# Down products of the second feed-forward sublayer, chunks 0 to 7, as pairs of 64-row half-array products

## The edit

In the second feed-forward sublayer (f == 1) the down products of chunks 0 to 7 no longer use all 128 rows of the array at once. Each of the 24 products becomes two: one of rows 0 to 63 and one of rows 64 to 127, of the same 512 columns. The two that stand next to each other in program order write different banks: the upper half works on bank i % 4 and the lower on bank (i + 2) % 4, and over four groups each half visits all four banks. Two new semaphores, counted by TensorE and waited on by TensorE, keep one half from a bank until the other half's group of two groups earlier on that bank is complete. `rows` stays in use in the other feed-forward sublayers.

```diff
--- before.py
+++ after.py
@@ -268,6 +268,7 @@
         f_step, f_exp, f_ln, cum_ready, cum_out, decay_in, decay_ready = (
             sem("f_step"), sem("f_exp"), sem("f_ln"), sem("cum_ready"), sem("cum_out"), sem("decay_in"), sem("decay_ready"))
         stored = sem("stored")
+        upper_done, lower_done = sem("upper_done"), sem("lower_done")
 
 
         STAGE0 = {"nsa": 0, "fox": H}
@@ -1527,6 +1528,31 @@
                         last = row_products(slot, left, k, t, first and k == 0)
                 last.then_inc(unit_done, 1)
 
+            def half_array_rows(u, left, first, call):
+
+
+                pe.wait_ge(w_lo, u + 1)
+                wh, wl = wrows(u % RING)
+                for k in range(2):
+                    high, low = left(k)
+                    for i in range(4):
+                        group = 8 * call + 4 * k + i
+                        for p, (l, w) in enumerate(((high, wh), (high, wl), (low, wh))):
+                            for half_ in range(2):
+                                if p == 0 and half_ and group >= 2:
+                                    pe.wait_ge(upper_done, group - 1)
+                                if p == 0 and not half_ and 4 * k + i >= 2:
+                                    pe.wait_ge(lower_done, 7 * call + 4 * k + i - 1)
+                                elif p == 0 and not half_ and call:
+                                    pe.wait_ge(unit_done, u - 2)
+                                t, b = divmod((i + 2 * half_) % 4, 2)
+                                side = slice(64 * half_, 64 * half_ + 64)
+                                last = mm(ps[:, YB + 2 * t + b, :], l[side, t * P:(t + 1) * P], w[side, k, 512 * b:512 * b + 512],
+                                          first and k == 0 and i < 2 and p == 0, False)
+                                if p == 2 and not (half_ and k == 1 and i == 3):
+                                    last.then_inc(lower_done if half_ else upper_done, 1)
+                last.then_inc(unit_done, 1)
+
             def last_rows(u, left, t, between=None):
 
 
@@ -1661,7 +1687,10 @@
                         pe.wait_ge(pre_evac, 1)
                     pe.wait_ge(hlo_ready, NCH * f + c - 1)
                     u = down_unit(u0, c - 2)
-                    rows(u, u % RING, left_of(c - 2), c == 2)
+                    if f == 1:
+                        half_array_rows(u, left_of(c - 2), c == 2, c - 2)
+                    else:
+                        rows(u, u % RING, left_of(c - 2), c == 2)
                 for j in range(2):
                     pe.wait_ge(prod_ready, NCH * f + NCH - 2 + j)
                     twin_features(gate_unit(u0, NCH - 1) + j, chunk_bank(NCH - 1 + j))
```

## The program it belongs to

```python
def swiglu(x, w_gate, w_up, w_down):            # x 256 x 1024, hidden width 2816
    return (jax.nn.silu(x @ w_gate) * (x @ w_up)) @ w_down

for i in range(2):
    y = swiglu(rms_norm(h, g[0]), ffn_w_gate[i, 0], ffn_w_up[i, 0], ffn_w_down[i, 0])
    h = h + 0.5 * rms_norm(y, g[1])
    ...                                         # token mixer
    y = swiglu(rms_norm(h, g[4]), ffn_w_gate[i, 1], ffn_w_up[i, 1], ffn_w_down[i, 1])
    h = h + 0.5 * rms_norm(y, g[5])
```

## Where the time went without the edit

| | |
|---|---|
| median of 3 runs (lowest to highest) | 996.98 us (996.24 to 997.06) |
| span of the profiled execution | 994.7 us |
| TensorE products (PE): busy, instructions | 984.4 us (99%), 5047 |
| TensorE stationary loads (PEld) | 814.3 us (82%), 5047 |
| VectorE, ScalarE, GpSimd busy | 78%, 49%, 12% |
| the chain that ended last, by engine | PE 97%, ACT 1%, DMA 1% |

### Profiler output for the unedited kernel

The page is one execution under the profiler, slowest core; times in us unless marked ns, Lnnn a source line. Parts: engine busy times, 40 slices in busy tenths (PEclk is TensorE's granted clock), DMA queues, the critical chain, the costliest instruction groups (busy, mean ns, idle before and its releaser), DMA issues.

```text
span 994.7 us, 13105 instructions
## 1 busy us (share of the span) xinstructions
PE 984.4 (99%) x5047; PEld 814.3 (82%) x5047; DVE 774.1 (78%) x1336; ACT 484.0 (49%) x640; POOL 116.8 (12%) x215
## 2 busy tenths in 40 slices
PE   8999999999999999999999999999999999999997
PEld 7788888898777888888888888888888788888886
DVE  5997878756796799878778988787568778988784
ACT  5443344645675553434463434346457654434342
POOL 1000000222372300000030000001103330000000
PEclk9999999999999999999999999999999999999999
DMA  8767779367403366557725555592494346565651
GB/s 253 263 220 255 238 258 301 110 189 226 157 2 127 128 221 202 191 191 240 268 100 196 189 193 200 184 336 85 142 296 162 132 138 203 181 209 178 203 188 67
DMA packets 139478, 189.51 MB, mean 191 GB/s; under 512 B 8498, under 2 KB 121495, under 8 KB 139416
## 3 DMA queue, kind: packets, MB, share of 16 engines
q1 hardware_dynamic: 134790, 172.83, 52.9%
q0 software_dynamic: 4480, 15.77, 4.7%
q10 hardware_dynamic: 146, 0.07, 0.0%
HBM read 185.99 MB, written 1.09 MB: 188 GB/s over the span
## 4 chain that ended last, share of the span: by engine, by line
PE 97%; ACT 1%; DMA 1%; DVE 0%; POOL 0%; issue 0%; SPq 0%; DVEq 0%; POOLq 0%; ACTq 0%
PE ps L1334 95%; PE ps L1770 1%; PE ps L1581 1%; DMA raw<-in_ffn_w_gate 1%; ACT work L719 0%; POOL work L494 0%; DVE late L1086 0%; PE ps L1879 0%; ACT xhl L620 0%; ACT whi L588 0%; DVE work L1067 0%; DVE res L913 0%; DVEq L129 0%; ACT pairs L774 0%; POOLq L129 0%
## 5 line engine op out<-in xcount | busy, mean ns | idle before, releaser
L1334 PE MATMUL ps<-whi,xhl 128*128 128x512 f32 (+1 forms) x1664 | 387.6, 378 | 0.7 <-ACT xhl L620 0.7
L580 ACT ACTIVATE whi<-raw 128x2048 fp32r<-128x2048 f32 x145 | 277.6, 1914 | 219.1 <-DMA raw<-in_ffn_w_up 104.5
L872 DVE TENSOR_TENSOR wlo<-raw,whi 128x2048 fp32r<-128x2048 f32 x140 | 318.3, 2292 | 53.3 <-ACT whi L580 52.2
L1334 PEld LDWEIGHTS ps<-whi,xhl 128*128 128x128 f32 x1664 | 299.7, 188 | 60.2 <-issue 3.0
L1334 PE MATMUL ps<-wlo,xhl 128*128 128x512 f32 (+1 forms) x800 | 204.8, 385 | 0.0
L973 DVE STREAM_TRANSPOSE work<-work 32x128 f32<-32x128 f32 x640 | 193.8, 303 | 9.3
L1334 PEld LDWEIGHTS ps<-wlo,xhl 128*128 128x128 f32 x800 | 148.5, 188 | 29.5
L1334 PE MATMUL ps<-whi,hhi 128*128 128x512 f32 x320 | 124.5, 389 | 0.0
L1334 PE MATMUL ps<-wlo,hhi 128*128 128x512 f32 x320 | 124.5, 389 | 0.0
L1334 PE MATMUL ps<-whi,hlo 128*128 128x512 f32 x320 | 124.5, 389 | 0.0
L1334 PE MATMUL ps<-xhl,whi 128*128 128x512 f32 (+1 forms) x416 | 93.3, 376 | 0.0
(11 more groups left out here) (177 smaller groups left out, 703.2 us busy)
## 6 DMA issues: line engine op xcount, KB each, us to landing
raw<-in_ffn_w_down SPq DMA_DIRECT2D x44, 1024.0 KB, 4.9
raw<-in_ffn_w_gate SPq DMA_DIRECT2D x65, 512.0 KB, 3.7
raw<-in_ffn_w_up SPq DMA_DIRECT2D x65, 512.0 KB, 4.7
raw<-in_fox_w_in SPq DMA_DIRECT2D x9, 1024.0 KB, 5.4
raw<-in_ffn_w_gate SPq DMA_DIRECT2D x7, 1024.0 KB, 5.2
raw<-in_ffn_w_up SPq DMA_DIRECT2D x7, 1024.0 KB, 5.3
raw<-in_nsa_w_in SPq DMA_DIRECT2D x7, 1024.0 KB, 5.3
big<-in_nsa_cmp_w POOLq DMA_DIRECT2D x8, 512.0 KB, 6.6
```

What stands on the lines that cost most here:

```text
L580: nc.scalar.activation(whi[:, u % RING, :], raw_of(u), ACT.Copy).then_inc(w_hi, 1)
L872: nc.vector.tensor_tensor(wlo[:, u % RING, :], raw_of(u), whi[:, u % RING, :].bitcast(F32), ALU.subtract).then_inc(w_lo, 1)
L1334: return nc.tensor.matmul(out_, l, r, start=start, stop=stop)
```

## Timing with the edit

The kernel needs nearly the same time, 0.44% more.

| | before | after |
|---|---|---|
| median (lowest to highest), 4 runs each | 996.75 us (996.24 to 997.06) | 1001.39 us (1000.28 to 1001.97) |
| ratio to before, 95% interval | | 1.0044 (1.0031 to 1.0056) |
| span of the profiled execution | 994.7 us | 999.9 us |

The change makes the kernel slower by 3.1 to 5.6 us. The totals of the page after: TensorE products are busy all the time still, and their count has grown by 192, one new record for every product that was cut in two.

A forecast was written before the change was run, and what follows sets the result against it. The prediction took TensorE to bound the kernel, busy for all 145.00 us of the sublayer's stretch. Pairs at 0 to 2.5 us more and waits rarely stopping the stream summed to about +1 us: 998 us, range 995 to 1008.

The forecast's parts named there:

- Do the halves run at once?: Down products of chunks 0 to 7: two half products overlap, so a pair takes 0.225 to 0.24 us.
- the rate of the 64-row score products: Score products in alternating array halves: 16 records took 1.58 us; one after another their 3072 columns would need 2.9 us.
- the rival of no overlap: Down products: fp32r halves do not overlap, 192 more steps of 0.23 us, about 1040 us; slower in all had chance 0.41.
- The price of a pair: Each of 192 pairs in the down products costs 0 to 13 ns over a full product, 0 to 2.5 us more.
- The waits: Semaphore waits between halves: three pairs between, about 0.7 us, exceed a product's 389 ns, so they should rarely stop the stream.
- The sum of about +1 us: Whole kernel: pairs at 0 to 2.5 us more, waits rarely stopping the stream; 998 us predicted, chance of same 0.47.
- waits that break the stream: Rival: waits break TensorE's stream in each of 64 groups by 100 ns, giving 1003 us; slower in all had chance 0.41.

## Afterwards

### Why the prediction was right in its range and too low in its sum

**The cause.** The kernel became 4.6 us slower, and 3.9 us of that are there because TensorE now changes between 128-row and 64-row products 16 times, twice in each of eight chunks, and each change costs 0.25 us: from one chunk's down product to the next it is 16.32 us before and 16.81 us after, 0.49 us more for two changes. At a change the first load of the new row count starts only with its own product, where loads otherwise start one step ahead, under the product before; the loads stand idle for 0.35 us there. Runs show the cause from both sides. With half of the pairs and the same 16 changes the kernel lost about as much (1001.12 against 997.42 us for the kernel before on that chip); with the same products ordered for 32 changes it took 1004.42 us; with pairs in the gate and up products of chunks 2 to 9 too, so that only the two changes at the ends of that stretch remain, it took 997.26 us, ratio 0.9998 (0.9989 to 1.0006), though it had three times the pairs.

**Do the halves run at once?** The prediction said yes, from the rate of the 64-row score products, and put the rival of no overlap at 1040 us. Right: the record of a pair is as long as that of one full product (0.39 us), and the next pair starts one full product's step later, 0.227 us (a chunk of 16.32 us over its 72 products or pairs).

**The price of a pair.** It was put at 0 to 13 ns over a full product, 0 to 2.5 us in all. It is zero: with pairs throughout, a chunk takes 16.32 us, as before.

**The waits.** Each half waits for the other's work of two groups earlier on the same bank, and these waits were held to be covered by the three pairs between. Right: with the rotation over the banks and all new waits and counts left out the kernel still took 1001.56 us.

**The step that failed.** The sum of about +1 us (998 us) went by the steady rate of pairs and had no term for the borders of a run of pairs. The term left out is 16 changes of 0.25 us, 3.9 us; it makes up most of the 4.6 us measured, and lies inside the 3.1 to 5.6 us of the interval. The rivals were all prices of pairs or waits, none of a change. That 1001.39 us lies inside the range of 995 to 1008 us is luck: by the sum's own 0 to 2.5 us the kernel would have ended at 997 to 999.5 us, and the one rival that was priced inside the room above that, waits that break the stream (1003 us), cost nothing.

The sign of it stood in the trace of the kernel before. The loads for the 64-row score products in the rows that were quoted began with an idle time of 0.17 us whose releaser was "issue", behind 128-row products, and at each of the seven steps back from 64-row loads to 128-row loads there is an idle time of 0.33 us, as in this piece of the loads' timeline:

```profile
253.43 0.52 PEld L1334 LDWEIGHTS ps<-kvN,qT 64*128 64x128 f32 x8
254.28 3.52 PEld L1334 LDWEIGHTS ps<-xhl,whi 128*128 128x128 f32 x16 [0.33 <-issue]
```

The prediction read the count and the rate of the score products and not the bracket. The bracket alone proves nothing, for at 292.15 us loads without a change of form have one of 0.20 us. But an idle time put down to "issue" on an engine whose instructions are already in the program is a question to ask, not a blank.

The Trainium skill, "TensorEngine Tiling (Array Packing)", section Key Properties, says: "Changing tiling mode (not just tile) drains the TensorE", that is, lets it run empty. The traces agree as far as they show it: at each of the 16 changes the loads stand idle for 0.35 us, and the change costs 0.25 us. The same section says that different tiles can load and multiply in parallel, which the pairs' step of 0.227 us bears out.

**What stays open.** Between the two profiled spans lie 5.2 us. Set beside the kernel before, product by product, the stretch from 345 to 515 us, which holds every changed product, is 3.96 us longer; it is 3.95 us longer with half of the pairs, 7.17 with 32 changes, 3.95 without the new waits, and 0.46 with pairs throughout and two changes. The rest of the 5.2 us lies where nothing was changed: 0.4 us in the first 12 us of the kernel and about 0.85 us between 690 and 780 us, in the token mixer of layer 1. In the profiles of the other four kernels the first part is -0.2 to 0.7 us and the second 0.1 to 0.6, and neither goes with the number of changes; why they differ is not shown. Nor do the records show what ends the idle time at a change, or why the way into 64-row score products cost the loads of the kernel before only 0.17 us.

### What to carry to other kernels

Half-array products cost nothing here beside full ones when both halves were always paired (16.32 us a chunk either way), but nothing is gained on a product that fills all 128 rows anyway: the best case is the time before. Price the borders, not only the rate: count how often TensorE changes the number of rows, take 0.25 us for each when it is the bottleneck (measured on fp32r products that stream 512 columns; other products were not priced), and if small products must be mixed in, gather them into few long runs. In the profile, look at the idle time in front of the first load of each form.

### What was not expected of the hardware

After a change the stream is slow for some steps beyond the gap itself: behind the two long steps (0.31 and 0.34 us) the kernel after goes from 399.68 to 401.99 us in ten steps of 0.231 us, before it settles at 0.227. Of the 0.25 us about 0.09 are in the first step, 0.11 in the second and 0.05 in those behind. The same is seen behind the change back to full products: the first 16 of them take 3.78 us from start to start (388.22 to 392.00), and 3.63 us in the kernel before (386.99 to 390.62). So it belongs to the change and not to the pairs.
